# Convolution mixer over eight token phases, with raw blocks copied back to channels and normed there

## Chip, cores and metric

One Trainium2 chip, all 8 cores. Each core works on one prompt and on 16 sample sequences by itself; the cores exchange nothing. The metric is the device time in microseconds (us) of the slowest core.

## What is computed

One step of a four-layer decoder trunk. A core has 2048 prompt tokens and 64 sample tokens (16 sequences of 4), each 1024 channels wide. Layers 0 and 2 mix tokens by pooling and a spatial gate and are not changed. Layers 1 and 3 mix by a Conformer convolution, and each layer is followed by an MLP with a squared ReLU. Shortened:

```python
def causal_dwconv(g, hist, w_dw, b_dw):          # depthwise, CONV_WIDTH = 31 taps
    ext = jnp.concatenate([hist.astype(g.dtype), g], axis=1)
    y = lax.conv_general_dilated(ext, w_dw[:, None, :], ..., feature_group_count=D_CONV)
    return y + b_dw, ext[:, -CONV_HIST:]

def conformer_conv_layer(x, hist, g_norm, w_pw1, w_dw, b_dw, ln_g, ln_b, w_pw2):
    h = rmsnorm(x, g_norm)
    z = h @ w_pw1                                            # (B, L, 2*D_CONV)
    glu = z[..., :D_CONV] * jax.nn.sigmoid(z[..., D_CONV:])
    c, new_hist = causal_dwconv(glu, hist, w_dw, b_dw)
    c = jax.nn.silu(layernorm(c, ln_g, ln_b))                # norm over the 1024 channels
    return x + c @ w_pw2, new_hist

def sqrelu_ffn(x, g_norm, w1, w2):
    h = rmsnorm(x, g_norm)
    return x + jnp.square(jax.nn.relu(h @ w1)) @ w2
```

## The kernel before

X holds the residual stream in fp32, channels on partitions (8 groups of 128) and tokens along the row. Tokens come in five tiles: 0 to 3 of 512 prompt tokens and tile 4 of the 64 sample tokens. A is a bf16 tensor of the same shape, the ring four pages of weights, work a scratch area whose views overlap. Every engine has its program written out by hand (pe_c, act_c, dve_c, pool_c, sp_c for the convolution layer, pe_ffn and its like for the MLP), in the order in which it runs; semaphores tie them. SP and POOL issue the DMAs, each in its own order: a wait in SP's program holds all that SP issues later.

A convolution layer has three stages.

First projection (pe_c, the tiles in the order MIXT = 0, 4, 1, 2, 3): the normed tile (hs) is multiplied with both halves of w_pw1, 128 matmuls per prompt tile; ScalarE forms the sigmoid (L977), VectorE the product (glu, L1258). The norm of the next tile runs meanwhile: squares on ScalarE (L838), sums over the channel groups on VectorE (L1065), one matmul with ones (pe_norm, L594), root on ScalarE (L846, L851), eight multiplies on VectorE (L1076). Only tile 0 is normed in the MLP ahead.

Convolution: the kernel splits tokens into four phases. SP shuffles glu (in the ring's pages 2 and 3) into gluP: 32 blocks of 32 channels, partition = phase x 32 + channel, 512 columns (L397). A block is convolved by 9 matmuls of 512 columns with 32-wide diagonal matrices (dgs) that VectorE builds from the taps (L1270), and 9 of 16 columns for the sample. ScalarE evicts each block twice (L989 as fp32 to the ring, L993 its square), VectorE casts it to bf16 (L1285), and two matmuls (sums, L768 and L770) add it and its square to the sums over all channels. The first build waits for ncp, the output of the last glu columns (L419), whose source gl lies under the buffers of the build. POOL loads pw2 when the first projection has ended.

Norm and output projection: the norm is applied in phase order, 128 columns of all 32 blocks at a time (quarter): VectorE subtracts the mean (L1302) and multiplies with the root (L1305), ScalarE applies gain, bias and SiLU in 32 instructions (L1011), SP copies the normed quarter back to channels with 16 copies (A<-work, L426), and 64 matmuls (proj) project it; VectorE adds the result to X with a stride of four tokens (L1320). The norms of the MLP's first two tiles (ffn_first) lie between the quarters. POOL loads the MLP's first weights into ring pages that the fp32 blocks held, after certain SiLUs of the last quarter (L439).

Of the kernel before, what the change touches and what calls it, by code (L numbers as in the profile page):

```python
# [12 lines left out]
D = 1024  # L13
SEQ = 2048
# [7 lines left out]
NB = 32  # L22
ND = 9
GC = 8 + SEQ // 4
# [6 lines left out]
PC_LNG = 144  # L31
PC_LNB = 208
PC_GLG = 272
PC_GLB = 280
PC_N = 288
# [59 lines left out]
def write_program(tables):  # L95
# [12 lines left out]
    scP = din("scP", [2, 128, NB, 8, NSEQ])  # L108
    wP_d = din("wP", [2, 128, NB, 4 * ND])
# [7 lines left out]
    blk32_d = din("blk32", [128, 32])  # L117
    blk4_d = din("blk4", [128, 128])
# [22 lines left out]
    def signal(name):  # L141
# [8 lines left out]
    d_wP, d_hc, d_shs, d_gl, d_pw2, d_sos = (signal(n) for n in ("d_wP", "d_hc", "d_shs", "d_gl", "d_pw2", "d_sos"))  # L150
    d_sh = [signal("d_sh%d" % j) for j in range(3)]
    d_so = [signal("d_so%d" % j) for j in range(4)]
# [10 lines left out]
    sigm, stgs, convw, convsq, silued, clog, croot = (  # L163
        signal(n) for n in ("sigm", "stgs", "convw", "convsq", "silued", "clog", "croot"))
# [16 lines left out]
    blk32 = sb("blk32_sb", [128, 32], BF16)  # L181
    blk4 = sb("blk4_sb", [128, 128], BF16)
# [3 lines left out]
    WORKB = 41088  # L186
# [40 lines left out]
    hs = [wview(8192 * j, [8, 512], BF16) for j in range(2)]  # L227
    gluP = A[:, 0:NB * GC].rearrange("p (b s) -> p b s", s=GC)
    gsP = wview(16384, [NB, ND, NSEQ], BF16)
    dgs = [wview(25600 + 2304 * j, [4 * ND, 32], BF16) for j in range(3)]  # L230
    sgs = [wview(25600, [512], F32), wview(27904, [512], F32)]
    gl = wview(29952, [8, NS], F32)
    stg_s = wview(12288, [8, 4, NSEQ], BF16)
    wP = wview(36864, [NB, 4 * ND], BF16)
    pw2 = wview(0, [8, D], BF16)
    sqb = [wview(32512 + 2304 * j, [512], BF16) for j in range(2)]
    cvb = [wview(33536 + 2304 * j, [512], BF16) for j in range(2)]
    mean, var = wview(36864, [528], F32), wview(38976, [528], F32)
    louts = [wview(16384 + 8192 * j, [NB, 128], BF16) for j in range(2)]
    csv = wview(32768, [NB, NSEQ], F32)  # L240
    stage = ring[:, 2:4, :].rearrange("p a (c q s) -> p (a c) q s", q=4, s=SEQ // 4)
# [8 lines left out]
    def w2_page(l, q):  # L250
        return (2 * q + 1 + l % 2) % 4

    MIXT = [0, 4, 1, 2, 3]
    PS1, PS2, PSS = 5, 6, 7
# [3 lines left out]
                2: {0: [("a", 2, 3)], 1: [("a", 2, 4)], 2: [("f", 2, 0)], 3: [("f", 2, 1)], 4: [("f", 2, 2)]}}  # L258

    def ffn_norm(l, q, ti):  # L260
# [12 lines left out]
    for l in range(DEPTH):  # L273
        if l % 2 == 0:
            big_norms += [k for st in range(5) for k in AB_NORMS[l][st]]
        else:
            big_norms += [("c", l, t) for t in MIXT[1:]] + [("f", l, 0), ("f", l, 1)]
        big_norms += [ffn_norm(l, q, ti) for q in range(4) for ti in range(5) if ffn_norm(l, q, ti)]
# [6 lines left out]
    def norm_dst(key):  # L285

        t = TILES[key[2]]
        if key[0] == "c":
            return hs[MIXT.index(key[2]) % 2][:, :, :t.n]
# [19 lines left out]
    def qs(ap):  # L309
        return ap.rearrange("p (s q) -> p q s", q=4)  # L310

    def ph(ap):
        return ap.rearrange("p (q s) -> p q s", q=4)
# [5 lines left out]
    def cv(l, lo, hi, a, b):  # L319
        v = ring[:].rearrange("p a n -> p (a n)").bitcast(F32).rearrange("p (b s) -> p b s", s=512)  # L320
        return v[:, lo:hi, a:b]
# [68 lines left out]
    def sp_c(l):  # L390
        i = l // 2
        gp = gluP.rearrange("p (c i) s -> p c i s", i=4)

        def shuffle_in(j, hf, c0, c1):
            for q in range(4):
                for ii in range(4):
                    SP.e.dma_start(out=gp[32 * q:32 * q + 32, c0:c1, ii, 8 + 256 * hf:264 + 256 * hf],  # L397
                                   in_=stage[32 * ii:32 * ii + 32, c0:c1, q, 256 * hf:256 * hf + 256]
                                   ).then_inc(*d_sh[j].up(l, 16))

# [4 lines left out]
        SP.wait_ge(*d_hc.at(l))  # L405
        gvw = gsP.rearrange("p (c i) d n -> p c i d n", i=4)
        with nc.allow_non_contiguous_dma(reason="16 new columns"):
            for q in range(4):
                for ii in range(4):
                    SP.e.dma_start(out=gvw[32 * q:32 * q + 32, :, ii, 8, :],  # L410
                                   in_=stg_s[32 * ii:32 * ii + 32, :, q, :]).then_inc(*d_shs.up(l, 16))
        SP.wait_ge(*glu.at((l, 1, 7)))
        SP.wait_ge(*oacc.at(("o", l - 1, 3, 4, 7)))
        shuffle_in(0, 0, 0, 8)
        SP.wait_ge(*glu.at((l, 3, 3)))
        shuffle_in(1, 1, 0, 4)
# [3 lines left out]
        shuffle_in(2, 1, 4, 8)  # L420

        def shuffle_out(sig, o, x0, w):
            ov = o.rearrange("p (c i) s -> p c i s", i=4)
            for r in range(4):
                for ii in range(4):
                    SP.e.dma_start(out=Av[32 * ii:32 * ii + 32, :, x0 + w * r:x0 + w * r + w],  # L426
                                   in_=ov[32 * r:32 * r + 32, :, ii, 0:w]).then_inc(*sig.up(l, 16))
        for t in range(3):
            SP.wait_ge(*silued.at((l, t, 31)))
            shuffle_out(d_so[t], louts[t % 2], 512 * t, 128)  # L430
        SP.wait_ge(*silued.at((l, "s")))
        with nc.allow_non_contiguous_dma(reason="16 new columns"):
            shuffle_out(d_sos, louts[0], SEQ, 16)
        SP.wait_ge(*silued.at((l, 3, 31)))
        shuffle_out(d_so[3], louts[1], 1536, 128)
# [5 lines left out]
    def load_w1(l, q):  # L441
        p = w1_page(l, q)
        load(p, 0, (l, "w1", q), rview(p, 0, 8, 1024), w1_d[l].rearrange("(kc p) n -> p kc n", p=128)[:, :, q * 1024:(q + 1) * 1024])
# [22 lines left out]
    def pool_program():  # L466
# [95 lines left out]

    def pool_c(l):
# [48 lines left out]
    def pe_ffn(l):  # L612
        def hidden(q, ti):
            t, p, key = TILES[ti], w1_page(l, q), ffn_norm(l, q, ti)
            w1 = rview(p, 0, 8, 1024)
            for j in range(8):
# [7 lines left out]
                if j == 0:  # L624
                    PE.wait_ge(*d_w[p][0].at((l, "w1", q)))
# [840 lines left out]
```

## Time and profile before

| | us |
|---|---|
| median of three runs | 3163.62 |
| lowest and highest run | 3162.3 and 3594.27 |
| the profiled execution, its own time | 3164.6 |
| its span, core 6 (slowest) | 3163.5 |
| spans of the eight cores | 3148.7 to 3163.5 |
| TensorE busy (x 15343) | 2725.5 |
| VectorE busy (x 2257) | 1533.7 |
| ScalarE busy (x 1398) | 878.4 |
| mean granted TensorE clock | 0.936 |

The highest of the three runs was disturbed and is not used. Times within the execution are counted from the start of the span. The rows further down are of core 6; a line such as L1076 is a line of the kernel before, and A<-work is what is written and what is read.

### The profile page before, as it was taken

The numbers are of one execution on the slowest core, as the hardware profiler recorded it, in microseconds if no ns is written. First come the engines' busy times: TensorE is split into PE (matmuls) and PEld (weight loads), VectorE is DVE, ScalarE is ACT, GpSimd is POOL, SyncE is SP. The second block draws the span as 40 slices with busy tenths as digits, with TensorE's granted clock in tenths as the row PEclk, the third lists the DMA queues.
The fourth block names the chain that finished last, engine by engine and source line by source line (L and its number), as shares of the span: only waits on it lengthen the run. The fifth ranks groups of instructions, "written<-read, shape, count | busy, mean of one in ns | idle before, by whom it ended". The sixth has DMA issues, their size and how long they took to land.

```text
span 3163.5 us, 41160 instructions; the slowest of 8 cores (3148.7 to 3163.5 us)
## 1 busy us (share of the span) xinstructions
PE 2725.5 (86%) x15343; PEld 1273.5 (40%) x15343; DVE 1533.7 (48%) x2257; ACT 878.4 (28%) x1398; POOL 156.8 (5%) x172
## 2 busy tenths in 40 slices
PE   4989999997793389999998899999887545999997
PEld 1434444443341134444443444444433212444443
DVE  4656433354365544434565644335344653544346
ACT  3333112113146221111234311112232651311122
POOL 2220000000000000000022100000000000000000
PEclk9989999998896699999999999999998877999998
DMA  9015311310401611132030522311113027021103
GB/s 193 26 39 80 54 27 28 54 15 12 79 1 40 103 31 27 27 54 37 6 54 1 92 34 47 54 27 28 18 32 56 14 38 111 1 54 27 27 1 110
DMA packets 163185, 139.18 MB, mean 44 GB/s; under 512 B 89424, under 2 KB 112336, under 8 KB 162896
## 3 DMA queue, kind: packets, MB, share of 16 engines
q0 software_dynamic: 59296, 93.50, 18.9%
q1 hardware_dynamic: 103696, 43.06, 6.2%
q8 instruction: 127, 2.08, 0.3%
q14 instruction: 66, 0.54, 0.1%
HBM read 202.70 MB, written 14.15 MB: 69 GB/s over the span
## 4 chain that ended last, share of the span: by engine, by line
PE 76%; DVE 8%; SPq 4%; ACT 4%; issue 3%; DMA 3%; POOL 1%; DVEq 0%; ACTq 0%; POOLq 0%
PE psum L598 70%; PE psum L787 4%; SPq L426 4%; ACT work L1011 2%; DVE work L1076 1%; DVE A L1065 1%; DMA work<-wsTs 1%; DMA ncp<-work 1%; POOL work L556 1%; DVE A L1076 1%; DVE work L1158 1%; DVE A L1163 1%; SPq L410 1%; DMA A<-work 1%; PE psum L768 0%
## 5 line engine op out<-in xcount | busy, mean ns | idle before, releaser
L598 PE MATMUL psum<-A,ring 128*128 128x512 bf16 (+1 forms) x6400 | 1182.3, 347 | 22.8 <-DVE A L1076 16.1
L598 PE MATMUL psum<-work,ring 128*128 128x512 bf16 (+1 forms) x6400 | 1168.6, 345 | 21.6 <-DVE work L1076 20.7
L598 PEld LDWEIGHTS psum<-A,ring 128*128 128x128 bf16 x6400 | 544.9, 99 | 642.2 <-issue 55.0
L598 PEld LDWEIGHTS psum<-work,ring 128*128 128x128 bf16 x6400 | 542.9, 99 | 633.7 <-issue 35.2
L866 ACT ACTIVATE work<-psum 128x512 f32<-128x512 f32 x528 | 315.2, 597 | 1554.9 <-PE psum L598 1549.4
L1112 DVE TENSOR_TENSOR work<-psum,work 128x512 bf16<-128x512 f32 x528 | 362.8, 691 | 578.8 <-ACT work L866 578.8
L1088 DVE TENSOR_TENSOR X<-psum,X 128x512 f32<-128x512 f32 x594 | 408.2, 690 | 413.5 <-PE psum L598 413.5
L598 PE MATMUL psum<-A,work 128*128 128x512 bf16 (+1 forms) x640 | 130.4, 370 | 121.0 <-DMA A<-work 121.0
L787 PE MATMUL psum<-A,work 128*128 128x512 bf16 x576 | 137.9, 386 | 37.9 <-DVE work L1270 37.8
L1076 DVE SCALAR_TENSOR_TENSOR A<-X,pcols_sb,n_rt 128x512 bf16<-128x512 f32 x192 | 138.0, 743 | 17.1 <-ACT n_rt L851 17.1
L598 PEld LDWEIGHTS psum<-A,work 128*128 128x128 bf16 x640 | 57.6, 104 | 193.0 <-issue 141.4
L594 PE MATMUL psum<-A,ones_b 128*128 128x512 bf16 (+1 forms) x35 | 13.2, 383 | 141.3 <-DVE A L1065 141.3
L838 ACT ACTIVATE A<-X 128x2048 bf16<-128x2048 f32 (+1 forms) x63 | 109.2, 1760 | 44.4 <-DMA X<-xT 33.2
L1258 DVE TENSOR_TENSOR ring<-psum,work 128x512 bf16<-128x512 f32 x64 | 44.0, 691 | 152.7 <-PE psum L598 108.2
L1320 DVE TENSOR_TENSOR X<-psum,X 128x512 f32<-128x512 f32 x64 | 66.8, 1079 | 88.9 <-PE psum L598 88.9
L1011 ACT ACTIVATE work<-ring,pcols_sb 128x128 bf16<-128x128 f32 x256 | 99.4, 480 | 25.9 <-DVE ring L1305 25.9
L1270 DVE TENSOR_TENSOR work<-blk_sb,work 128x1152 bf16<-128x1152 bf16 x64 | 86.4, 1352 | 31.9 <-DMA ncp<-work 31.9
L439 POOL DMA_DIRECT2D ring<-ffn_w x32 | 28.1, 880 | 1483.7 <-PE psum L598 1054.2
L1065 DVE TENSOR_TENSOR A<-A 128x2048 bf16<-128x2048 bf16 (+5 forms) x105 | 70.2, 670 | 64.7 <-ACT A L838 57.5
L787 PEld LDWEIGHTS psum<-A,work 128*128 128x128 bf16 x576 | 56.1, 98 | 108.5 <-issue 54.0
L598 PE MATMUL psum<-ring,A 128*128 128x512 bf16 (+1 forms) x272 | 65.4, 400 | 19.5 <-DVE A L1076 10.6
L977 ACT ACTIVATE work<-psum 128x512 f32<-128x512 f32 (+1 forms) x80 | 41.0, 521 | 142.7 <-PE psum L598 137.2
(104 smaller groups left out, 1051.8 us busy)
## 6 DMA issues: line engine op xcount, KB each, us to landing
ring<-ffn_w POOLq DMA_DIRECT2D x32, 2048.0 KB, 17.5
ring<-c_w_pw POOLq DMA_DIRECT2D x4, 2048.0 KB, 16.2
A<-work SPq DMA_DIRECT2D x128, 64.0 KB, 2.2
yT<-X SPq DMA_DIRECT2D x8, 1024.0 KB, 4.2
ring<-ab_w_in POOLq DMA_DIRECT2D x6, 1024.0 KB, 13.8
X<-xT SPq DMA_DIRECT2D x3, 2048.0 KB, 26.2
ring<-ab_w_out POOLq DMA_DIRECT2D x2, 2048.0 KB, 33.1
A<-ring SPq DMA_DIRECT2D x32, 128.0 KB, 3.2
```

The source lines that it names most:

```text
L426: SP.e.dma_start(out=Av[32 * ii:32 * ii + 32, :, x0 + w * r:x0 + w * r + w], in_=ov[32 * r:32 * r + 32, :, ii, 0:w]).then_inc(*sig.up(l, 16))
L598: ins = PE.e.matmul(out, lhsT=lhs(k), rhs=rhs(k), start=(k == 0), stop=(k == 7), skip_group_check=True)
L787: PE.e.matmul(psum[:, b, :], lhsT=dg[:, 4 * d:4 * d + 4, :], rhs=gluP[:, blk, 8 - d:520 - d], start=(d == 0), stop=(d == ND - 1))
L838: ACT.e.activation(out=norm_dst(key)[:, lo:hi, :], in_=X[:, lo:hi, t.x0:t.x0 + t.n], func=AF.Square).then_inc(*squared.up(key + (hi,)))
L866: ACT.e.activation(out=rbs[n % 2], in_=psum[:, banks.of["h", l, q, ti, j], :], func=AF.Relu).then_inc(*relued.up((l, q, ti, j)))
L1011: ACT.e.activation(out=o[:, blk, :], in_=cv(l, blk, blk + 1, 128 * t, 128 * t + 128)[:, 0, :], func=AF.Silu, scale=pc(PC_LNG + i * NB + bl ...
L1065: DVE.e.tensor_tensor(out=sq[:, 0:w, :], in0=sq[:, 0:w, :], in1=sq[:, w:2 * w, :], op=ALU.add).then_inc(*added.up(key + (w,) if w > 1 else ...
L1076: DVE.e.scalar_tensor_tensor(out=out, in0=x, scalar=pc(norm_gain(key) + c), in1=r, op0=ALU.mult, op1=ALU.mult).then_inc(*normed.up(key + ( ...
L1088: DVE.e.tensor_tensor(out=x, in0=ps, in1=x, op=ALU.add).then_inc(*xnew.up(key))
L1112: DVE.e.tensor_tensor(out=hb[:, j, :] if ti < 4 else hb[:, :, :NS], in0=psum[:, banks.of["h", l, q, ti, j], :] if ti < 4 else smp(psum[:, ...
L1270: DVE.e.tensor_tensor(out=dgs[blk % 3], in0=blk32[:].unsqueeze(1).to_broadcast([128, 4 * ND, 32]), in1=wP[:, blk, :].unsqueeze(2).to_broad ...
L1320: DVE.e.tensor_tensor(out=xo, in0=ph(psum[:, banks.of["p", l, ti, o], :t.n]), in1=xo, op=ALU.add).then_inc(*xnew.up(("p", l, ti, o)))
```

## The change

The two convolution layers are reworked; layers 0 and 2 stay. The changes are these.

- Eight token phases instead of four: 64 blocks of 16 channels, partition = channel x 8 + phase, 256 columns, and 5 diagonal steps instead of 9 (NB, ND, HALO, wP, blk8). A block is 5 matmuls of 256 columns and 5 of 16 columns. The built matrices have two buffers instead of three, and the taps come in eight loads (load_wP).
- The shuffle in is 64 copies of 64 KB, each from 16 partitions of the stage to all 128, after the glu chunk of tile 3: five of each eight on SP, three on POOL.
- The convolved block is evicted once, as fp32 with its bias, to one of five buffers (evs), and SP copies it raw to channels: 16 partitions of Dv, the ring seen as 8 groups x 8 phases x 256. The buffers lie over gl and stg_s, so the first five evictions wait for ncp.
- Squares, casts and sums are taken from Dv by channel group and tile: for tiles 0 and 1 during the convolution, for tiles 2 and 3 between the projection groups of tile 0.
- Norm and SiLU run in channel order, tile by tile: two passes over four groups each for mean and root, one SiLU per group, which writes A directly in token order. Nothing is copied back after it. X is added to without a stride.
- Tiles 0 and 1 are normed in the MLP ahead (ffn_norm); the order of tiles is 0, 1, 4, 2, 3; the root and the multiplies of the MLP's tile 1 move into its first hidden tile (late_norm).
- load_w1 is split into two halves, in all layers.

```diff
-NB = 32
-ND = 9
-GC = 8 + SEQ // 4
+NB = 64
+ND = 5
+HALO = 4
+GC = HALO + SEQ // 8
+NEV = 5
+NSH = 5
...
-    MIXT = [0, 4, 1, 2, 3]
+    MIXT = [0, 1, 4, 2, 3]
...
-            if ti == 2:
-                return "c", l + 1, 0
+            if ti < 4:
+                return "c", l + 1, ti - 2
...
+    gl = wview(33792, [8, NS], F32)
+    evs = [wview(30720 + 1024 * j, [256], F32) for j in range(NEV)]
+    Dv = ring[:].rearrange("p a n -> p (a n)").bitcast(F32).rearrange("p (c q s) -> p c q s", q=8, s=SEQ // 8)
...
     def sp_c(l):
+        for c in range(8):
+            shuffle_in(SP, 0, l, c, 0, NSH)
         SP.wait_ge(*glu.at((l, "new", 7)))
             SP.e.dma_start(out=ncp[i], in_=gl[:, :, 0:32]).then_inc(*d_gl.up((l, "p"), 16))
+        for blk in range(NB):
+            c, ii = blk // 8, blk % 8
+            if blk == 0:
+                SP.wait_ge(*cacc.at((l, 3, 7)))
...
+            SP.wait_ge(*convw.at((l, blk)))
+            SP.e.dma_start(out=Dv[16 * ii:16 * ii + 16, c, :, :], in_=evs[blk % NEV]).then_inc(*d_ev[blk % NEV].up((l, blk), 16))
...
+    def shuffle_in(eng, j, l, c, i0, i1):
+
+        eng.wait_ge(*glu.at((l, 3, c)))
+        for i in range(i0, i1):
+            eng.e.dma_start(out=gluP[:, 8 * c + i, HALO:GC], in_=stage[16 * i:16 * i + 16, c, :, :]
+                            ).then_inc(*d_sh[c][j].up((l, i), 16))
...
     def pe_c(l):
+            if blk % 2 == 0:
+                b = pe_take(("cv", l, blk // 2), convw, (l, blk + 1), blk // 2 % 3)
...
+            if blk % 8 == 5 and c:
+                sums(c - 1, (0, 1))
+        sums(7, (0, 1))
...
+        PE.wait_ge(*silued.at((l, 0, 7)))
+        for o in range(8):
+            group(0, o, o % 4)
+            sums(o, (2, 3))
+        PE.wait_ge(*silued.at((l, 1, 7)))
+        for o in range(8):
+            group(1, o, o % 4)
...
     def act_c(l):
+            ACT.wait_ge(*conv.at((l, blk | 1)))
+            if blk >= NEV:
+                ACT.wait_ge(*d_ev[blk % NEV].at((l, blk - NEV)))
+            else:
+                ACT.wait_ge(*d_gl.at((l, "p")))
+                ACT.wait_ge(*d_shs.at(l))
+            ACT.e.activation(out=evs[blk % NEV], in_=psum[:, banks.of["cv", l, blk // 2], 256 * (blk % 2):256 * (blk % 2) + 256],
+                             func=AF.Identity, bias=pc(PC_BDW + i * NB + blk)).then_inc(*convw.up((l, blk)))
+            if blk % 8 == 3 and blk > 8:
+                conv_landed(ACT, l, blk // 8 * 8 - 1)
+                squares(blk // 8 - 1, (0, 1))
...
     def dve_c(l):
+        variance(0)
+        variance(1)
+        minus_mean(0, 0)
+        minus_mean(0, 1)
+        times_root(0, 0)
+        times_root(0, 1)
+        sample_in(1)
+        minus_mean(1, 0)
+        minus_mean(1, 1)
+        times_root(1, 0)
+        times_root(1, 1)
+        for o in range(8):
+            copies(o, (2, 3))
+            add(0, o)
+        variance(2)
+        variance(3)
+        for g in range(2):
+            minus_mean(2, g)
+            add(1, 2 * g)
+            add(1, 2 * g + 1)
```

## Rows read from the trace of the kernel before

**Rows 1.** Table of stages, layers 1 and 3: stretch, length, busy us, clock, DMA, GB/s
```profile
core 6: us, PE busy (x) PEld busy (x) DVE busy (x) ACT busy (x) POOL busy (x), PEclk, DMA share, GB/s
700.90:845.00 144.10, 122.00 (x646) 56.15 (x644) 58.26 (x92) 48.58 (x65) 2.56 (x3) 0.93 0.22 35
845.00:1132.00 287.00, 153.36 (x1027) 72.73 (x1028) 148.25 (x167) 112.61 (x215) 4.37 (x5) 0.76 0.35 56
845.00:865.50 20.50, 0.00 (x0) 0.00 (x0) 2.01 (x4) 0.00 (x0) 0.87 (x1) 0.57 0.96 141
865.50:952.50 87.00, 85.41 (x640) 41.79 (x640) 53.00 (x64) 40.58 (x64) 0.00 (x0) 0.98 0.04 6
952.50:1132.00 179.50, 67.95 (x387) 30.93 (x388) 93.24 (x101) 72.03 (x151) 3.49 (x4) 0.68 0.43 71
984.50:1000.10 15.60, 15.58 (x64) 6.53 (x64) 8.38 (x8) 7.19 (x19) 0.00 (x0) 0.89 0.22 47
2250.00:2396.00 146.00, 122.81 (x677) 57.21 (x673) 58.81 (x93) 48.57 (x65) 2.56 (x3) 0.92 0.22 34
2396.00:2677.00 281.00, 153.75 (x1031) 73.06 (x1032) 148.53 (x168) 112.60 (x215) 4.37 (x5) 0.77 0.35 58
```

**Rows 2.** Waits of TensorE, 700 to 1170 us: total, times, longest
```profile
PE psum L598 <- DMA A<-work: 61.0, 2, 32.0
PE psum L594 <- DVE A L1065: 49.4, 3, 26.2
PE psum L787 <- DVE work L1270: 21.4, 2, 20.9
```

**Rows 3.** Chain of waits, 840 to 870 us: start, us, what
```profile
845.78 18.32 DMA ncp<-work
```

**Rows 4.** Timeline of TensorE: start, us, line, form, count, idle before
```profile
567.92 2.03 PE L598 MATMUL psum<-A,ring 128*128 128x64 bf16 x64
...
817.02 27.79 PE L598 MATMUL psum<-work,ring 128*128 128x512 bf16 x128 [1.28 <-DVE work L1076]
```

**Rows 5.** Groups on VectorE, 690 to 1240 us: count, busy us, mean ns
```profile
L1270 DVE TENSOR_TENSOR work<-blk_sb,work 128x1152 bf16<-128x1152 bf16 x32 | 43.2, 1352 | 18.5 <-DMA ncp<-work 18.5
...
L1302 DVE TENSOR_TENSOR ring<-ring,work 128x1024 f32<-128x1024 f32 x16 | 19.5, 1221 | 8.9 <-ACT work L1001 8.9
L1285 DVE CAST work<-ring 128x512 bf16<-128x512 f32 x32 | 13.7, 427 | 33.2 <-ACT ring L989 31.0 <-PE psum L770 2.2
L1065 DVE TENSOR_TENSOR A<-A 128x2048 bf16<-128x2048 bf16 x4 | 4.9, 1220 | 17.6 <-ACT A L838 17.6
```

**Rows 6.** Groups on ScalarE, 690 to 1240 us: count, busy us, mean ns
```profile
L1011 ACT ACTIVATE work<-ring,pcols_sb 128x128 bf16<-128x128 f32 x128 | 49.7, 479 | 12.6 <-DVE ring L1305 12.6
L989 ACT ACTIVATE ring<-psum,pcols_sb 128x512 f32<-128x512 f32 x32 | 22.0, 687 | 67.2 <-PE psum L790 67.2
...
L846 ACT ACT_TABLE_LOAD x6 | 7.7, 1283 | 7.1 <-PE psum L594 7.0
...
L1028 ACT ACTIVATE work<-work 128x512 bf16<-128x512 f32 x1 | 0.6, 613 | 0.0
```

**Rows 7.** DMA, 790 to 800 us, then GB/s by fortieths, 3125 to 3163 us
```profile
DMA packets 3963, 1.92 MB, mean 192 GB/s; under 512 B 239, under 2 KB 3962, under 8 KB 3962
...
q1 hardware_dynamic: 3962, 1.91, 98.9%
...
A<-ring SPq DMA_DIRECT2D x14, 128.0 KB, 3.2
...
GB/s 0 0 254 384 384 82 0 0 0 0 0 0 0 17 0 0 0 0 0 0 0 321 386 364 390 379 364 2 0 0 0 0 166 390 379 364 369 377 276 162
```

**Rows 8.** DMA issues, 1055 to 1120 us: KB each, us to landing
```profile
A<-work SPq DMA_DIRECT2D x16, 64.0 KB, 22.9
```

**Rows 9.** Timeline of TensorE in the MLPs of layer 0
```profile
280.03 12.25 PE L598 MATMUL psum<-A,ring 128*128 128x512 bf16 x56 [1.60 <-DVE A L1076]
...
639.85 0.38 PE L594 MATMUL psum<-work,ones_b 128*128 128x512 bf16 x1 [0.70 <-DVE work L1065]
```

**Rows 10.** DMA issues of the whole execution (the page): KB each, us to landing
```profile
ring<-ffn_w POOLq DMA_DIRECT2D x32, 2048.0 KB, 17.5
```

More of the change, by code:

```diff
@@ L404, in sp_c @@
         SP.wait_ge(*stgs.at(l))
-        SP.wait_ge(*d_hc.at(l))
-        gvw = gsP.rearrange("p (c i) d n -> p c i d n", i=4)
+        SP.wait_ge(*zeroed.at((l, "new")))
         with nc.allow_non_contiguous_dma(reason="16 new columns"):
             for q in range(4):
[L409 to L416, printed above, removed]
+                for ii in range(8):
+                    SP.e.dma_start(out=gsP[q:128:8, ii:NB:8, 4, :],
+                                   in_=stg_s[16 * ii:16 * ii + 16, :, q, :]).then_inc(*d_shs.up(l, 16))
+        for c in range(8):
+            shuffle_in(SP, 0, l, c, 0, NSH)
         SP.wait_ge(*glu.at((l, "new", 7)))
@@ new lines, in silu @@
+        def silu(t, c):
+            ACT.wait_ge(*cnorm.at((l, t, c // 4)))
+            ACT.e.activation(out=oct_(Av[:, c, 512 * t:512 * t + 512]), in_=cv(c, t), func=AF.Silu,
+                             scale=pc(PC_CLG + 8 * i + c), bias=pc(PC_CLB + 8 * i + c)).then_inc(*silued.up((l, t, c)))
+        mean_square(0)
+        mean_square(1)
+        roots((0, 1))
+        for c in range(8):
+            silu(0, c)
+        for c in range(8):
+            squares(c, (2, 3))
+            silu(1, c)
@@ new lines, in act_c @@
+        mean_square(2)
+        mean_square(3)
+        ACT.wait_ge(*d_sos.at(l))
+        ACT.e.activation(out=sqb_s, in_=Ds, func=AF.Square).then_inc(*convsq.up((l, "s")))
+        act_squares(("f", l, 0), 0)
+        act_squares(("f", l, 0), 1)
+        roots((2, 3))
+        for c in range(8):
+            silu(2, c)
+        for c in range(8):
+            silu(3, c)
+        ACT.wait_ge(*lsum.at((l, "s")))
+        b = banks.of["ls", l]
+        ACT.e.activation(out=rs_s, in_=psum[:, b, 0:NS], func=AF.Square).then_inc(*meansq.up((l, "s")))
@@ L1355, in dve_c, with variance @@
-        quarter(3)
-        ffn_first(1)
-        proj(2)
-        proj(4)
-        proj(3)
+            if blk == 32:
+                sample_in(0)
+            if blk % 8 == 3 and blk > 8:
+                conv_landed(DVE, l, blk // 8 * 8 - 1)
+                copies(blk // 8 - 1, (0, 1))
+        conv_landed(DVE, l, NB - 1)
+        copies(7, (0, 1))
+        def variance(t):
+            DVE.wait_ge(*meansq.at((l, t)))
+            DVE.wait_ge(*lsum.at((l, t, 7)))
+            DVE.e.tensor_tensor(out=rs[t % 2], in0=psum[:, ps_sq(t), :], in1=rs[t % 2], op=ALU.subtract
+                                ).then_inc(*cstat.up((l, t)))
@@ new lines, in dve_c @@
+        DVE.wait_ge(*d_sos.at(l))
+        DVE.e.tensor_copy(cvb_s, Ds).then_inc(*cvcopy.up((l, "s")))
+        for g in range(2):
+            times_root(2, g)
+            add(1, 2 * g + 4)
+            add(1, 2 * g + 5)
+        dve_add_chunks(("f", l, 0))
+        for g in range(2):
+            minus_mean(3, g)
+        for g in range(2):
+            times_root(3, g)
+        b = banks.of["ls", l]
+        DVE.wait_ge(*meansq.at((l, "s")))
+        DVE.wait_ge(*lsum.at((l, "s")))
+        DVE.e.tensor_tensor(out=rs_s, in0=psum[:, b, NS:2 * NS], in1=rs_s, op=ALU.subtract
+                            ).then_inc(*cstat.up((l, "s", "var")))
@@ new lines, in dve_c @@
+        DVE.e.tensor_tensor(out=Ds, in0=Ds, in1=psum[:, b, 0:NS].unsqueeze(1).to_broadcast([128, 8, NS]), op=ALU.subtract
+                            ).then_inc(*cstat.up((l, "s", "sub")))
+        DVE.wait_ge(*croot.at((l, "s")))
+        DVE.wait_ge(*cstat.at((l, "s", "sub")))
+        DVE.e.tensor_tensor(out=Ds, in0=Ds, in1=rs_s.unsqueeze(1).to_broadcast([128, 8, NS]), op=ALU.mult
+                            ).then_inc(*cnorm.up((l, "s")))
+        for o in range(8):
+            add(2, o)
+            dve_apply(("f", l, 0), o)
@@ L1361, in write_program @@
+        dve_add_chunks(("f", l, 1))
+        add(4, 7)
+        for o in range(8):
+            add(3, o)
     pe_program()
```

559 lines of the change are left out of this document (258 added, 301 removed).

## Prediction

> **What bounds the kernel now.** I read the table of stages first. The change touches only the two convolution layers (1 and 3) and the ends of the MLPs around them, so everything is worked out per layer and then doubled. In layer 1 the first projection takes 144.1 us, of which TensorE is busy 122; from its end, called T below, to the start of the MLP pass 287 us with TensorE busy only 153; layer 3 shows 146 and 281 [rows 1]. The 287 fall into 20.5 us with no matmul at all, 87 us of convolution in which TensorE is never idle for long, and 179.5 us of norm and output projection with TensorE busy for 68.
>
> Second, the list of waits says what TensorE waits for there: 61.0 us for the normed blocks copied back to channels (A<-work), 49.4 us for the partial sums of the MLP's first norms (L1065), and 20.9 us for the first diagonal matrices (L1270) [rows 2]. Third, the chain puts the last of these on one small output transfer, ncp, of 18.32 us [rows 3]: VectorE may not build before it has landed, as the buffers overlap. So the mixer is a chain of vector work, SiLU and copies, with the matmuls between them, and of the 431 us of layer 1 some 156 are no TensorE time.
>
> **First projection.** One 512-token tile is 128 matmuls in 27.79 us, so four are 111.2; the sample tile is twice 64 matmuls of 2.03 us [rows 4], 4.1; the floor is 115.2. The stalls of before go, as tiles 0 and 1 arrive normed from the MLP and the sample tile comes third. What is late next is the norm of tile 3: its eight multiplies must fit behind the last two chunks of tile 2; I allow 3 us. 118 instead of 144.1 and 146: a gain of 26 and 28.
> Where the moved steps go: one more norm in the preceding MLP costs the wait for its partial sums, 0.70 us there now; the late norm of tile 1 within the first hidden tile costs what the next tile's norm costs at this place, 1.60 us [rows 9]. Together 2.3 us lost per layer. The vector work itself is hidden by the MLP's matmuls.
>
> **Start of the convolution.** The build no longer waits for ncp, but ScalarE's evictions do: the five eviction buffers lie over its source. TensorE then gets through six blocks (three banks of two) and stands. On SP ncp is queued behind five 64 KB shuffles, and 14 issues took 10 us [rows 7], so it goes out near T+4; pw2's load goes out with it as before, when ncp took 18.3 us [rows 3]. If it lands as late again, the first copy leaves at about T+21; bounds are T+7 (a landing in the 3.2 us of an unloaded copy) and T+36 (below). I take 21, as both transfers meet as now.
>
> **Convolution.** Per block of 16 channels: TensorE 5 matmuls of 256 columns, 2.5 x 0.217 = 0.54 us, and five narrow ones of at most 0.03 [rows 4]; VectorE one build of 640 elements instead of 1152 in 1.352 us, between 0.8 us at the same rate and 0.49 at the rate of the plain bf16 add (2048 in 1.220) [rows 5], and a share of the casts, 0.1; ScalarE half of a 0.687 us eviction, with its fixed part some 0.47, and squares, 0.16 [rows 6]. So 0.9 us would do for all engines.
> The new term is the copy: each block goes raw, as 128 KB of fp32, into 16 partitions, 64 copies per layer. No such copy is in the trace. The nearest is the shuffle into 32 partitions, which ran the DMA engines at 98.9% with 192 GB/s [rows 7], 0.68 us for 128 KB. But the stores that use all 128 partitions reach 364 to 390 GB/s in the same trace [rows 7], so the rate depends on how many partitions one transfer spans. At 16 it should fall again: by the ratio of these two rows (a factor 1.4 for each halving) to 137 GB/s, 0.96 us; if it halves, to 96 GB/s, 1.37 us. I take 1.2 us, between the last two. All 64 then need 77 us, above the engines' 58: the copies set the pace. From T+21, with 1 us for the first eviction and issue and 2 us for the last landing, the raw blocks are complete at T+101.
> The Trainium skill, page "SBUF — State Buffer", section "Door 1: The DMA port swizzle", says that bandwidth follows the number of ports which the partitions reach, with 104 GB/s measured on partitions 0 to 15 and 189 on 0 to 31. The trace agrees at 32 partitions (192). By its 104 the copy would take an estimated 1.26 us, and the sum would be 8 us higher over both layers.
>
> **Norm and output projection**, from the last landing. (1) Last casts, squares and sums 1.7 us; squared means and variances 2.2; three of the four passes over 2048 fp32 elements, 2.3 us each (twice 1024 in 1.221 us without the second fixed part [rows 5]), 6.9; table load 1.28 and eight SiLUs of about 0.63 [rows 6], 6.3. TensorE starts at 17 us. (2) Its group 0 is done at 19 but the sums of tiles 2 and 3 wait for casts queued on VectorE behind tile 1's passes: at 24.4 the first round is over, then seven rounds of 12 matmuls, 2.6 us: 42.7. (3) Projection of tile 1, 13.9: 56.6. (4) The MLP norm waits for VectorE's passes over tile 2 and the adds: 5.5, then 1.5 of small matmuls: 63.6. (5) Tile 2, 13.9: 77.5. (6) Sample, whose SiLU comes after tile 3's: wait 4.1, work 2.0; tile 3, 13.9: 97.5. (7) After a gap the clock is low: the 64 matmuls after a gap of 32 us took 15.6 us at a granted clock of 0.89 [rows 1], 1.7 more than warm; for three gaps, 5. In all 102 us. The end lies at T+203.
> Nothing copied back stands at the end, so the last 64 KB copies, which landed after 22.9 us beside weight loads [rows 8], are gone; the MLP's weights start when the SiLUs of tile 3 have freed the ring, by the steps above some 26 us ahead of their use, and such a load lands after 17.5 us [rows 10].
>
> **Sum.** Layer 1: 287 - 203 = 84, and 26; layer 3: 281 - 203 = 78, and 28; minus 4.6 in the MLPs: 211 us. The profiled execution took 3164.6 us (1.1 beyond its span), 1 us more than the median of 3163.6: 3164.6 - 211.4 = 2953 us.
>
> **Rivals.** (A) The copies are hidden: they run at the 0.68 us of the 32-partition rows, and the 0.9 us of the engines is the pace. Against it: the step from 128 to 32 partitions. From six blocks done at T+22, 58 x 0.9 and 4 for the last landing: T+78 to T+80. 21 us less per layer: 2911 us.
> (B) The narrow transfers hurt twice: the shuffle in now reads 16 partitions as well; at 96 GB/s its 64 transfers of 64 KB take 44 us, against 24 us between the first glu chunk of tile 3 and T, so ncp lands near T+36, and the copies run at 1.37. Complete at T+126, 25 later: 3003 us. For it: the same rate argument; against: two queues now issue to different partitions at once.
> (C) The tail stays bound by VectorE, because its casts, passes and adds queue ahead of what TensorE waits for. VectorE was busy 93 of 179.5 us there [rows 1] and keeps most of it; if each step waits for the whole queue, the tail is 145 us: 86 more over both layers, 3040 us. In this form the change does little more than mend the two starts.
> (D) Slower: the ring of five eviction buffers. ScalarE may not evict a block until the copy five blocks before has landed, so the pace is a fifth of (landing + 1.3 us). The gain of 105 us per layer is used up at a pace of 1.2 + 105/64 = 2.85 us, a landing of 13 us; copies beside weight loads landed after 22.9 us [rows 8]. At a landing of 16 us the pace is 3.5: 147 us more per layer, 3247 us. Against it: pw2 is the only load there, and it is over when ncp lands.
>
> **Chances.** Forecast (2925 to 2985) 0.52; A 0.20; B 0.16; C 0.08; D 0.04. I predict 2953, the likeliest case. The range goes from 2890 (A with ncp some 10 us earlier in each layer) to 3020 (B with a tail 8 us longer per layer); it leaves out C, D and edges, under 2 in 10. Two per cent, about what a measurement of this kernel tells from no change, are 63 us, so 3100 and 3227: faster 0.93, same 0.04, slower 0.03 (most of D and none of the others).
>
> **What will show it.** The first projection at 118 us without gaps at tile starts. A gap of some 12 us at six blocks, ended by ncp. ScalarE's evictions waiting for copies, blocks 1.2 us apart (0.9 with waits on the build would be A). First projection group 17 us after the last landing, the tail near 102. I am wrong if copies of 16 partitions run as fast as those of 32, if ncp gets ahead of pw2's load, or if the DVE order of the tail makes TensorE wait more often than the four times named.

## The result and the profile after

The changed kernel's fastest run took 3045.67 us, beside 3162.3 for the kernel before; the ratio is 0.963, with a 95% interval of 0.9602 to 0.9658. So it is faster by about 117 us, and the forecast had 211: 3046 lies outside the range of 2890 to 3020. Runs in which the cores of one die showed a lower clock than those of the other are left out throughout.

The page of the changed kernel: span, then busy time of TensorE, VectorE and ScalarE.

```profile
span 3045.0 us, 41717 instructions; the slowest of 8 cores (3028.9 to 3045.0 us)
...
PE 2692.4 (88%) x15375; PEld 1289.6 (42%) x15375; DVE 1448.1 (48%) x2266; ACT 945.4 (31%) x1284; POOL 206.9 (7%) x251
```

Its table of stages in layer 1, which answers to [rows 1]: stretch, length, busy time of each engine, granted clock, share of the DMA engines, GB/s. T, the end of the first projection, is 817.0 here.

```profile
core 1: us, PE busy (x) PEld busy (x) DVE busy (x) ACT busy (x) POOL busy (x), PEclk, DMA share, GB/s
702.00:817.00 115.00, 113.58 (x638) 53.21 (x635) 39.99 (x72) 40.22 (x52) 14.92 (x25) 1.00 0.33 44
817.00:840.00 23.00, 4.64 (x62) 4.04 (x62) 4.54 (x10) 1.21 (x4) 3.03 (x5) 0.69 0.87 138
840.00:933.00 93.00, 61.43 (x612) 45.19 (x610) 32.98 (x73) 35.80 (x78) 2.64 (x5) 0.81 0.57 96
933.00:962.00 29.00, 0.58 (x3) 0.14 (x2) 20.15 (x13) 24.76 (x18) 0.00 (x0) 0.50 0.08 8
962.00:990.00 28.00, 23.93 (x96) 9.58 (x94) 11.14 (x22) 26.85 (x24) 0.00 (x0) 0.93 0.02 2
990.00:1065.00 75.00, 50.38 (x277) 22.56 (x278) 45.47 (x53) 58.33 (x45) 5.27 (x6) 0.82 0.47 66
```

The first row is the projection without gaps. The other five add to 248 us from T to the MLP, where [rows 1] had 287 and the forecast 203. In the last three ScalarE is the engine that is busiest, which no step of the forecast had.

The list of TensorE's waits from 690 to 1100 us, which answers to [rows 2]: total, times, longest.

```profile
PE psum L631 <- ACT A L1072: 42.6, 3, 28.4
PE psum L828 <- DVE work L1347: 24.5, 8, 6.0
PE psum L828 <- ACT work L1048: 16.8, 1, 16.8
```

The waits for blocks copied back and for the partial sums are gone. In their place stand three: for the SiLU (L1072), for the diagonal matrices once in each group of eight blocks (L1347, eight times), and for the first eviction (L1048). The third was forecast. The first two are the miss.

The copies of layer 1 (L443) in a view of their line: number, first and last issue, who waited, and landing.

```profile
L443 SPq DMA_DIRECT2D ring<-work x64: 547/547/1555, 839.3 to 927.3; - x64
...
  DVE n_rt L1355: 27.3, 8
  ACT work L1048: 11.0, 13
...
DMA to landing us min/median/max: 3.0/3.9/5.9
```

VectorE's timeline over one group of eight blocks: start, length, line, idle before and what ended it.

```profile
860.12 0.49 DVE L1347 TENSOR_TENSOR work<-blk_sb,work 128x640 bf16<-128x640 bf16 x1 [0.40 <-PE psum L831]
863.06 0.76 DVE L1355 CAST n_rt<-ring 128x512 bf16<-128x512 f32 x2 [2.45 <-DMA ring<-work]
863.74 0.89 DVE L1347 TENSOR_TENSOR work<-blk_sb,work 128x640 bf16<-128x640 bf16 x2
...
875.22 0.76 DVE L1355 CAST n_rt<-ring 128x512 bf16<-128x512 f32 x2 [2.26 <-DMA ring<-work]
```

TensorE after the same landing: the five matmuls of a block right after the stop, and of a later block of the same group.

```profile
864.38 1.23 PE L828 MATMUL psum<-A,work 128*128 128x256 bf16 x5 [2.80 <-DVE work L1347]
...
871.54 0.71 PE L828 MATMUL psum<-A,work 128*128 128x256 bf16 x5
```

The casts of a group's sums wait for the landing of that group's last copy, and the next builds stand behind them in VectorE's order; TensorE then has no matrix to use, and after the stop its matmuls are slower for a few blocks (1.23 us for five instead of 0.71; the granted clock of the whole stretch is 0.81). From one cast to the next are 12.2 us here and 11.4 to 12.2 over the layer, some 1.46 us per block. By these rows neither the copies (landed in 3.9 us, the evictions waiting for them only 13 times) nor the engines are the bound by themselves; the two take turns. Experiments e3, e5 and e6 test this.

Groups on ScalarE from 690 to 1070 us, then its timeline at the start of the tail; these answer to [rows 6].

```profile
L1072 ACT ACTIVATE A<-ring,pcols_sb 128x512 bf16<-128x512 f32 x32 | 76.6, 2734 | 0.0
...
L1039 ACT ACTIVATE work<-ring 128x512 bf16<-128x512 f32 x32 | 20.4, 685 | 9.0 <-DMA ring<-work 7.8 <-PE psum L810 1.2
```

```profile
943.07 18.55 ACT L1072 ACTIVATE A<-ring,pcols_sb 128x512 bf16<-128x512 f32 x8
```

Eight SiLUs take 18.55 us, 2.32 each, where the forecast had about 0.63. The squares of L1039 read the same block in the same order and are over in 0.685. They differ in the function and in the output: the squares write their 512 bf16 values side by side, the SiLU writes them 16 bytes apart, to put the tokens of the eight phases back in order.

### The profile page after: what moved, and what is told of

Read it like the earlier page. It is cut to its first block, busy times and chain, and to the rows that moved or that the text cites. A ratio compares the mean times of both kernels' runs of the same rounds, so it can differ in the third digit from the quotient of the medians.

```text
span 3045.0 us, 41717 instructions; the slowest of 8 cores (3028.9 to 3045.0 us)
## 1 busy us (share of the span) xinstructions
PE 2692.4 (88%) x15375; PEld 1289.6 (42%) x15375; DVE 1448.1 (48%) x2266; ACT 945.4 (31%) x1284; POOL 206.9 (7%) x251
## 4 chain that ended last, share of the span: by engine, by line
PE 78%; DVE 6%; ACT 5%; DMA 5%; issue 3%; POOL 1%; SPq 1%; DVEq 0%; ACTq 0%; POOLq 0%
PE psum L631 75%; ACT A L1072 3%; DMA ring<-work 2%; PE psum L828 1%; DMA ncp<-work 1%; DMA work<-wsTs 1%; DVE A L1141 1%; POOL work L572 1%; DVE work L1232 1%; PE psum L810 1%; DVE A L1237 1%; DVE A L1150 1%; PE psum L807 1%; ACT work L917 0%; DVE X L1150 0%
## 5 line engine op out<-in xcount | busy, mean ns | idle before, releaser
L631 PE MATMUL psum<-work,ring 128*128 128x512 bf16 (+1 forms) x6400 | 1156.3, 342 | 2.5 <-DVE work L1150 2.5
L917 ACT ACTIVATE work<-psum 128x512 f32<-128x512 f32 x528 | 314.9, 597 | 1459.7 <-PE psum L631 1449.9
L1162 DVE TENSOR_TENSOR X<-psum,X 128x512 f32<-128x512 f32 x660 | 452.2, 690 | 456.6 <-PE psum L631 456.6
L828 PE MATMUL psum<-A,work 128*128 128x256 bf16 x640 | 104.6, 304 | 87.1 <-DVE work L1347 48.0
L1072 ACT ACTIVATE A<-ring,pcols_sb 128x512 bf16<-128x512 f32 x64 | 153.2, 2736 | 0.0
L453 POOL DMA_DIRECT2D ring<-ffn_w x48 | 42.2, 885 | 1289.4 <-PE psum L631 1009.8
L1347 DVE TENSOR_TENSOR work<-blk_sb,work 128x640 bf16<-128x640 bf16 x128 | 61.4, 490 | 100.5 <-PE psum L831 99.8
L1048 ACT ACTIVATE work<-psum,pcols_sb 128x256 f32<-128x256 f32 x128 | 55.3, 472 | 143.3 <-PE psum L831 77.3
L1024 ACT ACTIVATE work<-psum 128x512 f32<-128x512 f32 x66 | 39.3, 596 | 139.7 <-PE psum L631 134.9
L572 POOL TENSOR_TENSOR work<-work 128x526 f32<-128x526 f32 (+5 forms) x60 | 63.4, 1057 | 159.8 <-DVE A L1253 111.8
```

The source lines that it names most:

```text
L572: POOL.e.tensor_tensor(out=sl(dst, lo, L), in0=sl(cur, lo, L), in1=sl(cur, lo - sh, L - sh), op=ALU.add).then_inc(*summed.up((l, T, g, ste ...
L631: ins = PE.e.matmul(out, lhsT=lhs(k), rhs=rhs(k), start=(k == 0), stop=(k == 7), skip_group_check=True)
L828: PE.e.matmul(psum[:, b, 256 * (blk % 2):256 * (blk % 2) + 256], lhsT=dg[:, d, :], rhs=gluP[:, blk, HALO - d:GC - d], start=(d == 0), stop ...
L917: ACT.e.activation(out=rbs[n % 2], in_=psum[:, banks.of["h", l, q, ti, j], :], func=AF.Relu).then_inc(*relued.up((l, q, ti, j)))
L1048: ACT.e.activation(out=evs[blk % NEV], in_=psum[:, banks.of["cv", l, blk // 2], 256 * (blk % 2):256 * (blk % 2) + 256], func=AF.Identity, ...
L1072: ACT.e.activation(out=oct_(Av[:, c, 512 * t:512 * t + 512]), in_=cv(c, t), func=AF.Silu, scale=pc(PC_CLG + 8 * i + c), bias=pc(PC_CLB + 8 ...
```

## Experiments

Theory W: the SiLU's price is its spread-out write, and it makes the tail 30 us longer. Theory O: the wait for the landing in VectorE's order makes the convolution 13 us longer. Two layers of both are about 86 of the 92 us missed. The rivals: the SiLU costs what it costs, or VectorE's queue holds the tail (the forecast's case C); the copies themselves hold the convolution.

All kernels start from the changed one. The table gives the time of the fastest run. The other two columns are read in layer 1 on the slowest core of the profiled execution, which is another run in most rows (in e7 one of 2985.2 us, in c2 one of 2957.1): when the last copy's data are there (start of the last casts, from T), and the tail from there to the MLP's first matmul.

| kernel | us | landed | tail |
|---|---|---|---|
| changed kernel | 3045.7 | T+114 | 133.5 |
| e1, TensorE reads spread | 3294.2 | T+111 | 260.5 |
| e2, VectorE adds spread | 2975.3 | T+116 | 101.5 |
| e3, casts later in the group | 3018.3 | T+100 | 136.0 |
| e4, weight load after ncp | 3036.3 | T+110 | 133.7 |
| e5, copies to 128 partitions | 3022.2 | T+90 | 138.6 |
| e6, casts two groups late | 3005.7 | T+96 | 136.2 |
| e7, e6 and eight buffers | 2970.9 | T+77 | 133.4 |
| c2, e2 and e6 | 2941.0 | T+96 | 101.4 |
| c1, e2 and e7 | 2906.6 | T+79 | 99.8 |

**e1 and e2: who takes the stride.** In both the SiLU writes side by side. In e1 TensorE reads the projection's operand with the 16-byte step; in e2 it reads in order, and VectorE adds the result to X with a step of 32 bytes.

```
-            ACT.e.activation(out=oct_(Av[:, c, 512 * t:512 * t + 512]), in_=cv(c, t), func=AF.Silu,
+            ACT.e.activation(out=by8(Av[:, c, 512 * t:512 * t + 512]), in_=cv(c, t), func=AF.Silu,
e1:
-                lambda k: Av[:, k, 512 * t:512 * t + 512])
+                lambda k: Av[:, k, 512 * t:512 * t + 512].rearrange("p (q s) -> p s q", q=8))
e2:
+            x = oct_(X[:, o, 512 * t:512 * t + 512])
+            DVE.e.tensor_tensor(out=x, in0=by8(psum[:, banks.of[key], :]), in1=x, op=ALU.add)
```

> The changed kernel, but SiLU writes its 512 results next to each other (phase order), and the projection matmuls read them with a stride of 8 elements instead, so that the result is unchanged. Theory W (the scattered 2-byte writes with a stride of 16 bytes make one SiLU take 2.3 us from start to start instead of about 0.63, and ScalarE sets the tail): SiLU falls to about 0.65 us, the tail of 134 us after the last landing falls to about 100, and both layers give back some 65 us: 2980 us, if TensorE reads a stride as fast as a row. If TensorE reads the stride at half rate, four projections of 13.9 us double and it is near 3080. Rival R (the reading in runs of 64, or the function itself, is slow): SiLU stays at 2.3 us, 3046 us. Rival Q (VectorE's queue sets the tail): SiLU falls, the time moves by less than 20 us.

> The changed kernel, but SiLU writes in phase order, the projection reads rows, and VectorE's add to X takes the stride (8 elements of fp32, 32 bytes, on X). Same computation. Theory W: SiLU falls to about 0.65 us; the add rises from 0.69 to 1.1 us as in the kernel before (stride of 16 bytes), 32 adds per layer, of which about half lie on the path: about 2990 us, some 55 us less than the changed kernel. Rival R: SiLU stays at 2.3 us and the adds cost extra: 3046 to 3060 us. Rival Q (VectorE's queue sets the tail): the added 13 us per layer on VectorE outweigh, 3046 or above.

e1 took 3294.2 us, ratio to the kernel before 1.0415 (1.0395 to 1.0436): slower than before, and beyond every time expected for it. e2 took 2975.3, ratio 0.9437 (0.9399 to 0.9475). First TensorE in e1 (one chunk of tile 0, then tile 1), with its clock in two chunks and in tile 1 (the clock is the figure behind POOL's), then SiLU and add in e2, and e2's first projection group.

```profile
955.90 7.07 PE L631 MATMUL psum<-A,work 128*128 128x512 bf16 x8
...
1015.91 55.27 PE L631 MATMUL psum<-A,work 128*128 128x512 bf16 x64
```

```profile
core 5: us, PE busy (x) PEld busy (x) DVE busy (x) ACT busy (x) POOL busy (x), PEclk, DMA share, GB/s
955.90:962.90 7.00, 7.00 (x10) 1.09 (x9) 0.43 (x1) 1.41 (x3) 0.00 (x0) 0.74 0.13 13
964.50:971.50 7.00, 7.00 (x10) 1.11 (x9) 0.43 (x1) 1.39 (x3) 0.00 (x0) 0.50 0.00 0
1015.90:1071.10 55.20, 55.20 (x65) 7.87 (x63) 15.34 (x14) 15.57 (x19) 0.00 (x0) 0.50 0.00 0
```

```profile
L1406 DVE TENSOR_TENSOR X<-psum,X 128x512 f32<-128x512 f32 x32 | 33.8, 1090 | 7.1 <-PE psum L631 7.1
...
L1072 ACT ACTIVATE A<-ring,pcols_sb 128x512 bf16<-128x512 f32 x32 | 23.7, 801 | 9.4 <-DVE ring L1395 9.4
```

```profile
940.13 5.75 ACT L1072 ACTIVATE A<-ring,pcols_sb 128x512 bf16<-128x512 f32 x8
...
946.13 3.57 PE L631 MATMUL psum<-A,work 128*128 128x512 bf16 x8 [15.62 <-ACT A L1072]
```

The same function on the same input takes 0.72 us instead of 2.32 (8 in 5.75), so the price was the write. TensorE's reading pays far more: 64 matmuls in 55.27 us instead of 13.97, four times as long. The granted clock stood at 0.50, the lower level (1.2 GHz), through these 55 us and at 1.00 in the 13.97. But two chunks at 0.74 and at 0.50 took the same 7.07 us, so with the step the time does not follow the clock; eight matmuls without the step at 0.50 take 3.57 (e2). VectorE's add with the stride takes 1.09 us instead of 0.69 and is mostly hidden. In e2 the tail is 101.5 us, though VectorE has more to do in it: case C is refuted as the cause, although its 3040 us lay near the result.

**e3 and e6: when the sums are taken.** e3 moves casts and squares of a group from the fourth to the seventh block of the next group (and the sums to the eighth); e6 leaves their place and takes them two groups late.

```
e3:
-            if blk % 8 == 3 and blk > 8:
+            if blk % 8 == 6 and blk > 8:
                 conv_landed(DVE, l, blk // 8 * 8 - 1)
                 copies(blk // 8 - 1, (0, 1))
e6:
-            if blk % 8 == 3 and blk > 8:
-                conv_landed(DVE, l, blk // 8 * 8 - 1)
-                copies(blk // 8 - 1, (0, 1))
+            if blk % 8 == 3 and blk > 16:
+                conv_landed(DVE, l, blk // 8 * 8 - 9)
+                copies(blk // 8 - 2, (0, 1))
```

> The changed kernel, but the casts, squares and sums of a finished channel group come three blocks later in the convolution loop (after block 6 of the next group, sums after block 7, instead of 3 and 5). Theory O (the programs' order: VectorE waits for the landing of the copies of the last group before it builds on, about 3 to 5 us in each of seven groups, and TensorE's clock falls in these gaps): the 93 us from the first eviction to the last sum fall to about 65 to 72, both layers give 40 to 55 us: about 2998 us. Rival N (narrow copies, as the prediction had it: 64 copies into 16 partitions set the pace): blocks stay 1.2 to 1.45 us apart, within 10 us of 3046.

> Casts, squares and sums of a group stand two groups behind the convolution instead of one, so that no engine waits for a landing inside the loop. Theory O (the wait for the landing in VectorE's order is the whole excess): a block goes at the engines' pace with the sums' share, 0.79 us plus some 3 us per eight, about 1.15 us; the convolution is 58 x (1.46 - 1.15) = 18 us shorter in each layer, the second pair of sums at the end costs 3: 3046 - 30 = 3016 or a little less. Rival P (the copies into 16 partitions, or the five buffers with a landing of 3.9 us, hold the pace when the casts do not): a block stays at 1.2 to 1.3 us, ScalarE waits for landings before its evictions, and the time is 3030 to 3040.

e3 took 3018.3, ratio 0.9559 (0.9523 to 0.9594), which is 27 us of the 40 to 55 expected: VectorE's casts still waited 12.0 us for landings there, the last group's 6.8 included. e6 took 3005.7, ratio 0.9528 (0.9429 to 0.9628). e6's copies and TensorE's waits for builds, then its last cast:

```profile
L443 SPq DMA_DIRECT2D ring<-work x64: 547/547/1687, 837.9 to 907.6; - x64
...
  ACT work L1049: 21.0, 35
...
DMA to landing us min/median/max: 3.2/4.5/5.9
```

```profile
PE psum L828 <- DVE work L1350: 3.6, 7, 1.4
...
911.29 0.76 DVE L1358 CAST n_rt<-ring 128x512 bf16<-128x512 f32 x2 [6.89 <-DMA ring<-work]
```

The wait for builds falls from 24.5 to 3.6 us, and the convolution ends 18 us earlier in the layer: theory O holds. Now ScalarE waits for copies 35 times instead of 13, as the forecast had expected of the change itself. From the first issue to the last data are 73.4 us, 1.15 us for each of the 64 copies, close to the 1.2 taken. So the rival was a real bound, standing just behind: most of the gain is theory O's, and what is left of the pace is in part the copies' (ScalarE waited 21.0 us for them, and 14.0 us in 11 waits for TensorE).

**e5: the width of a copy.** The copy goes to all 128 partitions instead of 16. This leaves out the way back to channels, so the values computed after it are others.

```
-            SP.e.dma_start(out=Dv[16 * ii:16 * ii + 16, c, :, :], in_=evs[blk % NEV])
+            SP.e.dma_start(out=Dv[:, c, ii, :], in_=evs[blk % NEV])
```

> Each block's copy goes from 128 partitions to 128 partitions instead of to 16; the bytes, their 1 KB pieces and all waits stay, but the blocks' data land in wrong rows, so the values computed after them are others. Theory L (the period of a group of eight blocks is set by the landing of its last copy, 3.9 us, and the landing is long because all 128 KB go into 16 partitions): landing falls to some 2.9 us as for the 128 KB of new rows when nothing else ran, the group's period from 11.7 to about 10.7 us, seven groups and the last landing in two layers: about 16 us less than the changed kernel, 3030. Theory F (the landing is the same for any width): 3046 as the changed kernel, period 11.7 us.

It took 3022.2 us, a single run and so without an interval; six of its cores were done by 2998 us, the other two by 3021. Theory L had 3030. First the landing, then casts of two neighbouring groups:

```profile
DMA to landing us min/median/max: 1.9/2.0/4.1
```

```profile
842.37 0.76 DVE L1355 CAST n_rt<-ring 128x512 bf16<-128x512 f32 x2 [1.14 <-DMA ring<-work]
850.45 0.76 DVE L1355 CAST n_rt<-ring 128x512 bf16<-128x512 f32 x2 [0.62 <-DMA ring<-work]
```

The same bytes in the same pieces land in 2.0 us instead of 3.9, and a group takes 8.1 us between these rows, 8.8 on the mean of six, instead of 11.7: more than theory L expected. The narrow destination is what makes the landing long, and the waiting order turns that into time. Shortening the landing alone brings the data to T+90, moving the casts alone to T+96 (e6), so the lost time needs both; the two together were not run.

**e4 and e7: the start.** e4 issues the output weight's load (pw2) only after ncp has landed. e7 is e6 with eight eviction buffers in the second half of pw2's place, so that evictions need not wait for ncp; pw2 is loaded in two halves, at block 39 and after the last landing.

```
e4:
+        POOL.wait_ge(*d_gl.at((l, "p")))
         POOL.e.dma_start(out=pw2, in_=w_pw2_d[i].rearrange("(kc p) n -> p kc n", p=128)).then_inc(*d_pw2.up(l, 16))
e7:
-NEV = 5
+NEV = 8
-    evs = [wview(30720 + 1024 * j, [256], F32) for j in range(NEV)]
+    evs = [wview(8192 + 1024 * j, [256], F32) for j in range(NEV)]
+            if c == 6:
+                POOL.e.dma_start(out=pw2[:, 0:4, :], in_=pw2_src[:, 0:4, :]).then_inc(*d_pw2.up((l, 0), 16))
+        conv_landed(POOL, l, NB - 1)
+        POOL.e.dma_start(out=pw2[:, 4:8, :], in_=pw2_src[:, 4:8, :]).then_inc(*d_pw2.up((l, 1), 16))
```

> The changed kernel, but POOL issues the load of pw2 only when ncp has landed. Theory C (ncp lands late, 17.4 us, only because it shares the DMA engines with that load): ncp lands in 3 to 5 us and the gap of 16.8 us before the seventh block shrinks to about 4. The load then runs beside the first copies, which land later: some 4 to 8 us are given back. Net 5 to 10 us per layer: about 3030 us. Rival: ncp is slow by itself (1024 pieces of 128 bytes): the gap stays and the time is 3046 us or a few more.

> As the kernel with casts two groups late, and the eviction buffers are eight, in the second half of the output weight's place, so that the first eviction does not wait for the new rows and the weight's two halves are loaded at block 39 and after the last landing. Theory S (the gap of 16.8 us after six blocks is the wait for the new rows that the 2 MB weight load makes late): the gap goes, 15 to 17 us in each of two layers, 30 to 34 us less than the kernel with late casts, about 2985; copies or engines then hold the pace at 1.06 to 1.15 us. Rival T (the gap only moves, since the first copies meet the shuffles that still run, or the second half of the weight, some 10 us, comes after the first outputs): at most 10 us less than the kernel with late casts.

e4 took 3036.3, ratio 0.9654 (0.9583 to 0.9724); e7 2970.9, ratio 0.9373 (0.9279 to 0.9468). DMA issues of e4 from 819 to 850 us (KB each, us to landing), then e7's copies:

```profile
work<-c_w_pw POOLq DMA_DIRECT2D x1, 2048.0 KB, 19.7
ring<-work SPq DMA_DIRECT2D x12, 128.0 KB, 8.2
...
ncp<-work SPq DMA_DIRECT2D x1, 128.0 KB, 2.9
```

```profile
L443 SPq DMA_DIRECT2D ring<-work x64: 547/558/1565, 836.2 to 904.1; - x64
...
DMA to landing us min/median/max: 3.6/6.7/12.0
```

ScalarE's evictions in e7, from the first to the last of a stretch:

```profile
857.61 0.84 ACT L1053 ACTIVATE work<-psum,pcols_sb 128x256 f32<-128x256 f32 x2 [1.76 <-PE psum L834]
...
879.67 0.84 ACT L1053 ACTIVATE work<-psum,pcols_sb 128x256 f32<-128x256 f32 x2 [0.34 <-PE psum L834]
```

In e4 ncp lands in 2.9 us instead of 17.4, so it was late because of the 2 MB load. But the load then meets the first copies (8.2 us instead of 3.9), and of the 17 us only 4 stay won in layer 1 and 9 in layer 3. The times alone do not tell e4 from the changed kernel, whose ratio of 0.963 lies in e4's interval. In e7 the gap is gone: the first copy is issued at T+5 instead of T+22, and the data are there 19 us earlier than in e6. With eight buffers instead of five a copy lands after 6.7 us instead of 4.5, and 64 of them still take 71.7 us, 1.12 each. That mean is no pure price of a copy: between the two rows 22 blocks go by in 22.06 us, 1.00 each, with one wait of an eviction for a copy (0.74 us) and the others for TensorE. The waits for copies lie before and behind that stretch, the longest (3.6 us) after half of pw2 was issued beside them at 873.56. So copies and engines together went at about 1.0 us there, with the DMA engines full (share 1.01), and the price of the copies alone was not measured.

**c2 and c1: together.** c2 mends only the two mis-sized steps (e2 and e6). c1 is e2 with e7.

> The two steps that the forecast mis-sized are mended and nothing else: SiLU writes contiguously (the add to the residual takes the stride), and casts, squares and sums stand two groups behind the convolution; ring, start and weight load are those of the changed kernel. Theory M (the whole miss against the forecast of 2953 is these two): the convolution ends 95 us after the projection and the tail takes 100 us, 195 us in all where the forecast had 203, so the time comes to 2953 less two times 8, about 2940. Rival (the gains overlap, or a third cause is left): 2965 or more.

> All that helped: SiLU writes contiguously and the add to the residual takes the stride, casts two groups late, eight eviction buffers in the weight's place. If the three causes are apart, as the theory has it, the gains add: 62 us (contiguous SiLU) and what the kernel with the eight buffers gains over the changed kernel, some 60: about 2925. Rival: the tail, short now, waits for the second half of the output weight, which starts to load only at the last landing; then 2940 to 2950.

c2's fastest run took 2941.0 us (no interval is on record), on the side of theory M and 12 us below the forecast of the change. Its landing at T+96 and tail of 101.4 make 197.6 us to the MLP, where the forecast had 101 + 102. c1 took 2906.6, ratio 0.9168 (0.9093 to 0.9242), and beats both kernels; it gained more than the 2925 expected, and its rival, a wait for the second half of the weight, does not show: the first group waits for the SiLU alone.

```profile
914.49 3.57 PE L634 MATMUL psum<-A,work 128*128 128x512 bf16 x8 [15.52 <-ACT A L1079]
```

## Why the prediction was wrong

- **First projection: right.** 115 us, with 118 forecast.
- **Start: right in its place, small in its wait.** The data of ncp were there 17.4 us after the issue at T+4.2, so at T+21.6, against 21. The gap was 16.8 us, not 12, as the six blocks were done by T+6; this changes nothing in the sum. That e4's order gives little back is the same collision seen from the other side.
- **Convolution: the failed step is "the copies set the pace".** The pace itself was near: with the wait taken out of the order a block takes 1.15 us in e6, 1.2 forecast, and the data are complete at T+96 against 101. (The 0.9 of the engines was a little short: 1.0 in e7, with the sums.) But the step took the larger of two paces, copies 1.2 and engines 0.9, as if they overlapped throughout. The casts' wait for the landing stands inside VectorE's order ahead of the builds, so once per group the engines stop while the last copy lands, and the copies stop while the engines work it off: 1.46 us, T+114. The share of 0.1 us for the casts priced their work, not what they wait for. The rows on the casts' wait were not to be had before, but the order was in the code.
- **Norm and output projection: the failed term is "eight SiLUs of about 0.63" in step (1).** It measured 18.55 us for eight, 2.32 each. The rows it was taken from [rows 6] are squares of 512 elements and a SiLU of 128, all written side by side. The first group then starts 31 us after the last data instead of 17 (18 in e2), the rounds of step (2) run at 3.5 us instead of 2.6, and the SiLU again ends the waits ahead of tiles 1 and 2 (2.27 and 11.94 us). With the write side by side the same steps sum to 101.5 us in e2, against 102 forecast, and each step ends within 4 us of its forecast.
- **The rivals.** A is out, as the copies are not hidden (the evictions wait for them in e6) and the data came at T+114, not T+78 to T+80. B is out: the shuffles landed after 2.6 us, and ncp at T+21.6, not T+36. C came near the time, 3040 us, by another cause (e2); that is luck. D would have needed landings of 13 us; they took 3.9.
- **Rule and trace.** The first row on the width of the transfers is e5's landing: 2.0 us into 128 partitions against 3.9 into 16. The Trainium skill, page "SBUF — State Buffer", section "Door 1: The DMA port swizzle", gives 104 GB/s for partitions 0 to 15 and more for more partitions; e5's landing agrees with the direction. The 131,072 bytes of a copy in e6's 1.15 us are 114 GB/s, but there several copies were in flight, each to another group of 16 partitions, so no run here shows the rate into one group. For the SiLU the Trainium skill, page "Advanced Engine Details and Errata", section "SBUF Cachelines", says that SBUF has lines of 16 bytes and that there is a penalty when each access goes to another line. A bf16 output with a 16-byte step is that case, and the traces agree: 2.32 us with the step, 0.72 without. It was a rule against this change that the forecast did not weigh.

Per layer the convolution came out 13 us over and the tail 31.5, the first projection 3 under: 83 of the 92 us in two layers. Layer 3 shows the same (115 us, T+114.6, a tail of 133.2). The rest lies outside these stretches: up to layer 1, from there to layer 3 and behind it the changed kernel takes 1, 7.5 and 5.5 us more than the kernel before, 14 where the forecast had 4.6. What costs these 9 us was not followed further.

## What to carry to other kernels

Price an instruction by a row with the same access pattern, output included: the same function on the same number of elements differed by a factor of three, and the best place for a stride was the engine that had slack, here VectorE, which also paid least for it. A wait for a transfer inside an engine's fixed order costs everything queued behind it; where the data are only needed later, take them one stage later, and only then ask which of the two paces is the larger. Here the small ncp, issued beside a 2 MB load, landed about when the load did (after 17.4 us, the load after 18.0); moving the load moved the collision (e4), and moving the buffers removed the wait (e7).

## What the runs showed of the hardware

- ScalarE writing 512 bf16 values per partition 16 bytes apart: 2.32 us (e2, side by side: 0.72).
- TensorE reading a bf16 moving operand of 512 columns 16 bytes apart: 0.86 us per matmul (55.27 for 64) instead of 0.22. With the step 8 matmuls took 7.05 us right after a gap and 7.07 later, the same in chunks with a granted clock of 0.50 and 0.74; without it 3.57 us at 0.50 and 1.89 at 1.00. Through the 55.27 us, with the engine always busy, the granted clock was 0.50.
- VectorE adding 512 fp32 from PSUM to SBUF with a step of 32 bytes in SBUF: 1.09 us instead of 0.69. ScalarE reading PSUM with such a step paid nothing that could be seen (0.596 us for the sigmoid of 512 elements, L1024, against 0.597 without a step in the kernel before, L977).
- Copies of 128 KB into 16 partitions: a landing of 3.9 us in the changed kernel, 4.5 in e6 and 6.7 with eight buffers in e7; 1.12 to 1.15 us from block to block on the mean, waits for engines included. Into 128 partitions a landing of 2.0 us.
